# Unread products in TensorE's waits, and a regrouped gate sum, in a one-layer hybrid decoder step

**Profiler page.** One profiled execution on the slowest core, in us unless ns is written; L12 is line 12 of the kernel. 1 busy time (PEld: TensorE's weight loads), 2 busy tenths in 40 slices (PEclk: granted clock), 3 DMA queues, 4 the chain that ended last, 5 costly groups with the idle time before them and its releaser, 6 DMA issues. The chain is left out here.

```text
span 3015.1 us, 50167 instructions
## 1 busy us (share of the span) xinstructions
PE 2846.5 (94%) x20343; PEld 2652.2 (88%) x20343; DVE 2326.9 (77%) x2969; ACT 1179.4 (39%) x1796; POOL 658.0 (22%) x450
## 2 busy tenths in 40 slices
PE   7999999999985888879998999999999999999998
PEld 6947889999864787658888999999999999999998
DVE  6149997996845665568868898989888888888887
ACT  4331222223843111663235555555555333333332
POOL 4553344683631442422410000000000000000000
PEclk9999999999996999869999999999999999999999
DMA  5543334687954010374434666666668765555543
GB/s 194 147 135 93 91 114 118 197 286 221 340 190 138 1 43 1 99 212 123 136 120 134 183 193 185 195 184 202 188 200 278 264 209 201 197 171 196 190 155 108
DMA packets 503428, 499.73 MB, mean 166 GB/s; under 512 B 33834, under 2 KB 438986, under 8 KB 501301
## 3 DMA queue, kind: packets, MB, share of 16 engines
q1 hardware_dynamic: 464336, 423.53, 46.0%
q0 software_dynamic: 12928, 42.02, 3.9%
q10 hardware_dynamic: 25936, 30.98, 3.0%
HBM read 381.13 MB, written 116.52 MB: 165 GB/s over the span
## 5 line engine op out<-in xcount | busy, mean ns | idle before, releaser
L3779 PE MATMUL om_ps<-om_hc,om_ring 128*128 128x272 f32 x5376 | 681.1, 290 | 9.3 <-issue 7.7
L3779 PEld LDWEIGHTS om_ps<-om_hc,om_ring 128*128 128x128 f32 x5376 | 680.0, 189 | 10.4 <-issue 7.8
L3796 PE MATMUL om_ps<-om_hc,om_ring 128*128 128x272 f32 x5376 | 680.6, 289 | 3.8 <-DVE om_ring L3828 3.0
L3796 PEld LDWEIGHTS om_ps<-om_hc,om_ring 128*128 128x128 f32 x5376 | 679.7, 189 | 4.7 <-DVE om_ring L3828 3.6
L4029 ACT ACTIVATE om_ring<-om_late 128x1024 fp32r<-128x1024 f32 x301 | 318.7, 1059 | 384.9 <-PE om_ps L3796 265.0
L3828 DVE TENSOR_TENSOR om_ring<-om_late,om_ring 128x1024 fp32r<-128x1024 f32 x301 | 366.0, 1220 | 72.0 <-ACT om_ring L4029 71.7
L598 PEld LDWEIGHTS pm_ps<-h,w_ring 128*128 128x128 f32 x2688 | 350.3, 190 | 14.7 <-issue 14.6
L598 PE MATMUL pm_ps<-h,w_ring 128*128 128x280 f32 x2688 | 354.9, 293 | 5.1 <-issue 4.1
L538 POOL TENSOR_TENSOR w_ring<-w_raw,w_ring 128x1024 fp32r<-128x1024 f32 (+2 forms) x102 | 233.1, 2308 | 285.0 <-ACT w_ring L641 284.8
L4029 ACT ACTIVATE om_ring<-om_raw 128x1024 fp32r<-128x1024 f32 x155 | 164.1, 1059 | 202.6 <-PE om_ps L3796 122.6
L624 PE MATMUL pm_ps<-w_ring,h 128*128 128x512 f32 (+2 forms) x1152 | 237.9, 365 | 2.7 <-PEq L2791 2.7
(11 more groups left out here) (607 smaller groups left out, 3926.8 us busy)
## 6 DMA issues: line engine op xcount, KB each, us to landing
hid_scratch<-om_x SPq DMA_DIRECT2D x64, 952.0 KB, 7.4
om_hc<-hid_scratch SPq DMA_DIRECT2D x56, 1088.0 KB, 11.5
w_raw<-in_w_in SPq DMA_DIRECT2D x112, 512.0 KB, 3.8
om_late<-in_w_up SPq DMA_DIRECT2D x85, 512.0 KB, 4.9
om_late<-in_w_down SPq DMA_DIRECT2D x85, 512.0 KB, 5.2
om_raw<-in_w_up SPq DMA_DIRECT2D x43, 512.0 KB, 5.1
om_raw<-in_w_down SPq DMA_DIRECT2D x43, 512.0 KB, 5.3
ao_raw<-in_w_out SPq DMA_DIRECT2D x32, 384.0 KB, 3.9
```

Source lines behind the costliest of these rows:

```text
L3779: last = pe.matmul(ps[:, bank_of(q, idx), 0:HM], f32r(ring[:, n % SLOTS, a, P * k:P * (k + 1)]), f32r(hc[:, c, b, k, :]), start=(idx in (0 ...
L3796: last = pe.matmul(ps[:, bank_of(q, idx) + i, 0:HM], w, f32r(hc[:, slot, b, GJ * half + j, :]), start=(idx in (0, 1, 3) and j == a == b == 0),
```

**Old kernel.**

| what | before |
|---|---|
| time, median of 3 (us) | 3023.45 (3023.38 to 3030.76) |
| profiled execution: time, and its span (us) | 3017.14, span 3015.1 |
| mean granted TensorE clock | 0.966 |
| TensorE busy (share of span), instructions | 2846.5 us (94%), 20343 |
| VectorE busy | 2326.9 us (77%) |
| ScalarE busy | 1179.4 us (39%) |
| granted clock at 20 to 40 us | 0.66 |
| at 160 to 180 us | 0.83 |
| at 900 to 920, 920 to 940, 940 to 960 us | 0.50, 0.76, 0.74 |
| at 960 to 980, 980 to 1000 us | 0.60, 0.84 |
| at 1540 to 1560 us | 0.87 |

**Reference program.**

```python
h = rmsnorm(x, g_mix)
qa, ka, va, qi, ki, wi, zb, xbc, dtb, qkv, zc, a_raw, b_raw = split_proj(h @ w_in_l)
...
o_a = attn_fn(q, k, v, qi, ki, wi)              # sparse attention, top-k keys
o_b, ssm_buf, ssm_S = mamba2_mixer(xbc, zb, dtb, ...)   # causal conv, SSD scan, 12 heads
o_c, gdn_buf, gdn_S = gdn_mixer(qkv, zc, a_raw, b_raw, ...)   # causal conv, delta rule, 6 heads
mix = jnp.concatenate([o_a.reshape(Bsz, T, D_A), o_b, o_c], axis=-1)
x = x + mix @ w_out_l
hm = rmsnorm(x, g_mlp)
x = x + jnp.square(jax.nn.relu(hm @ w_up_l)) @ w_down_l
# in both mixers: the gate and its sums in a chunk
dt = jax.nn.softplus((dt_raw + dt_bias).astype(jnp.float32))
cum = jnp.cumsum(dtc * A, axis=1)
w_end = jnp.exp(cum[:, -1:, :] - cum)[..., None]
```

**Modification.** A helper, `keep_busy`, issues a number of f32 products of `ones` with four copies of `ident` (128x128 by 128x512) into a PSUM bank that nobody reads then. It is called 2 and 7 times in the first norm, 8 and 28 times at the end of the two projections, 4 times at the end of `sample_scores`, 5 and 9 times at the beginning and the end of `convolve`, and 6, 14 and 3 times in `output_and_mlp`. In `convolve` the sums of the gates for the four whole tiles are one product each in place of four, and stand two turns later; the nine products with `members` are one; 18 loads that ScalarE issued are 9 there, and 3 on GpSimd. In `scans` the first tile's `scaled_inputs` stands ahead of the first yield.

```diff
...
                 last.then_inc(self.turned, 1)
+        keep_busy(pe, self.sb, self.rstd_ps[0], 2)
         pe.wait_ge(self.inv, 2)
...
         last.then_inc(self.spread, 1)
+        pe.wait_ge(self.evac, 17)
+        keep_busy(pe, self.sb, self.turn_ps[0], 7)
 
...
                     after.tensor(pe, n)
+            pe.wait_ge(evac, first_out[N - 1])
+            keep_busy(pe, sb, bank_of(first_out[N - 1] - 1), 8 if front else 28)
 
...
 QK_TURNS = 12
-LAST3_FROM, GATE_SUMS = 10, 14
+LAST3_FROM, GATE_SUMS = 10, 16
 PIECES = ((10, 13), (13, 17), (17, 22), (0, 6), (6, 10), (22, NCONV))
...
                                     "g_ready", "sums", "cums", "done"))
+        sums_in = sb['gathered'][RING + 8]
         za, wr, sq_ready, summed, root, wend_out = (sem(f"g_{n}") for n in ("za", "wr", "sq_ready", "summed", "root", "wend_out"))
...
             pool.memset(raw[:, :, :], 0.0).then_inc(cleared, 1)
+            pool.dma_start(sb["members"][:, :], consts["c_members"]).then_inc(sums_in, 16)
+            pool.dma_start(sb["upto"][:, :], consts["c_upto"]).then_inc(sums_in, 16)
+            pool.dma_start(sb["same"][:, :], consts["c_same"]).then_inc(sums_in, 16)
             pool.wait_ge(xlast_in, 16)
...
                 act.wait_ge(cleared, 1)
-                for i in range(5):
-                    rows = slice(P * i, P * i + NT[i])
-                    act.dma_start(raw[0:NT[i], i, 0:12], dram["projN"][rows, N_DT:N_DT + 12]).then_inc(raw_in, 16)
-                    act.dma_start(raw[0:NT[i], i, 12:24], dram["projN"][rows, N_A:N_A + 12]).then_inc(raw_in, 16)
+                for at, col in ((0, N_DT), (12, N_A)):
+                    whole = dram["projN"][0:4 * P, col:col + 12].rearrange("(i p) c -> p i c", p=P)
+                    act.dma_start(raw[:, 0:4, at:at + 12], whole).then_inc(raw_in, 16)
+                    act.dma_start(raw[0:TAIL, 4, at:at + 12], dram["projN"][4 * P:TOK, col:col + 12]).then_inc(raw_in, 16)
                 for dst, name, at, n in ((bias, "ssm_dt_bias", 0, 12), (bias, "gdn_dt_bias", 12, 6),
...
                     act.dma_start(dst[:, at:at + n], dram[name][0].partition_broadcast(P)).then_inc(g_par_in, 16)
-                act.dma_start(sb["upto"][:, :], consts["c_upto"]).then_inc(g_par_in, 16)
-                act.dma_start(sb["same"][:, :], consts["c_same"]).then_inc(g_par_in, 16)
-                act.dma_start(sb["members"][:, :], consts["c_members"]).then_inc(g_par_in, 16)
 
...
                 if n == 10:
-                    act.wait_ge(g_par_in, 128)
+                    act.wait_ge(g_par_in, 80)
                     act.activation(rate[:, :], alog[:, :], ACT.Exp).then_inc(rate_ready, 1)
...
                     step(dve.memset(rn[:, :, :], 1.0))
-                    dve.wait_ge(g_par_in, 128)
-                    dve.wait_ge(raw_in, 160)
+                    dve.wait_ge(g_par_in, 80)
+                    dve.wait_ge(raw_in, 64)
                     step(dve.memset(sb["cum"][:, :, :], 0.0))
...
                                                   in1=bc(rate[:, :].unsqueeze(1), [P, 5, 18]), op0=ALU.mult, op1=ALU.mult))
-                    for b in range(9):
-                        ins = dve.tensor_scalar(by_block[0:TAIL, b, :], g[0:TAIL, 4, :], sb["members"][0:TAIL, b:b + 1], None,
-                                                ALU.mult)
-                    ins.then_inc(g_ready, 1)
+                    dve.wait_ge(sums_in, 16 * HA + 48)
+                    dve.tensor_tensor(by_block[0:TAIL, :, :], bc(g[0:TAIL, 4, :].unsqueeze(1), [TAIL, 9, 18]),
+                                      bc(sb["members"][0:TAIL, :].unsqueeze(2), [TAIL, 9, 18]), ALU.mult).then_inc(g_ready, 1)
                     dve.wait_ge(exp_b, 1)
...
             def gate_sums():
+                pe.wait_ge(sums_in, 16 * HA + 48)
                 pe.wait_ge(g_ready, 1)
-                for i in range(5):
-                    m = P * (i == 4)
-                    n = NT[i]
-                    pe.matmul(ps[0:n, i, 0:18], sb["upto"][0:n, m:m + n], g[0:n, i, :], start=True, stop=True)
-                    pe.matmul(ps[0:n, i, 18:36], sb["same"][0:n, m:m + n], g[0:n, i, :], start=True, stop=True)
-                    if i < 4:
-                        pe.matmul(pe_ps[:, i, :], sb["ones"][:, :], g[:, i, :], start=True, stop=True)
-                pe.matmul(pe_ps[:, 4:13, :], sb["ones"][0:TAIL, :], by_block[0:TAIL, :, :], start=True, stop=True
-                          ).then_inc(sums, 1)
+                n = TAIL
+                pe.matmul(ps[:, 0:4, 0:18], sb["upto"][:, 0:P], g[:, 0:4, :], start=True, stop=True)
+                pe.matmul(ps[:, 0:4, 18:36], sb["same"][:, 0:P], g[:, 0:4, :], start=True, stop=True)
+                pe.matmul(pe_ps[:, 0:4, :], sb["ones"][:, :], g[:, 0:4, :], start=True, stop=True)
+                pe.matmul(ps[0:n, 4, 0:18], sb["upto"][0:n, P:P + n], g[0:n, 4, :], start=True, stop=True)
+                pe.matmul(ps[0:n, 4, 18:36], sb["same"][0:n, P:P + n], g[0:n, 4, :], start=True, stop=True)
+                pe.matmul(pe_ps[:, 4:13, :], sb["ones"][0:n, :], by_block[0:n, :, :], start=True, stop=True).then_inc(sums, 1)
 
...
 
+            big_bank = lambda n: big[n % 2][:, :, :].rearrange("p a b -> p (a b)")
+            keep_busy(pe, sb, big_bank(0), 5)
             for n in range(len(TURN_ORDER)):
...
                     gate_sums()
+            pe.wait_ge(copied[len(TURN_ORDER) % 2], len(TURN_ORDER) // 2)
+            keep_busy(pe, sb, big_bank(len(TURN_ORDER)), 9)
 
...
     return ap.broadcast_to(shape)
+def keep_busy(pe, sb, bank, times, width=512):
+    for _ in range(times):
+        pe.matmul(bank[:, 0:width], sb["ones"][:, :], bc(sb["ident"][:, :].unsqueeze(1), [P, width // P, P]),
+                  start=True, stop=True)
 
...
             def inverses():
+                scaled_inputs(0)
                 yield
-                scaled_inputs(0)
                 for i in range(5):
...
             add(N - 1)
+            keep_busy(pe, sb, t_ps[0][:, :, :].rearrange("p a b -> p (a b)"), 4)
 
...
 
+            keep_busy(pe, sb, ps[:, 7, :], 6)
             for t in range(KT):
...
                 for idx in range(7):
+                    if q == 0 and idx == 2:
+                        keep_busy(pe, sb, ps[:, 5, :], 14)
+                    if q == UPS and idx == 0:
+                        keep_busy(pe, sb, ps[:, 5, :], 3)
                     if q < UPS:
...
```

**Effect.** The kernel needs nearly the same time, 0.24% more.

| what | before | after |
|---|---|---|
| time, median of 21 runs (us) | 3027.68 (3016.98 to 3039.0) | 3035.16 (3025.45 to 3042.62) |
| ratio after to before, 95% interval | | 1.0024 (1.0012 to 1.0035) |
| profiled execution: time, span (us) | 3017.14, 3015.1 | 3037.87, 3035.8 |
| mean granted TensorE clock, profiled execution | 0.966 | 0.975 |

The kernel is slower by 0.24%, some 7 us, although TensorE's clock is higher. The two profiled executions differ by 20.7 us; the last experiment shows that much of that difference comes and goes within one program.

What follows compares the result with a forecast made beforehand. TensorE was taken to pace the kernel, with short waits at block changes. The terms, 11 - 8 + 3 - 7 + 4 + 4 = +7 us, were raised to +9 for restart latencies: 3032 us, range 3006 to 3046.

Steps and rivals of the forecast that it cites:

- The price of one product, 0.9 us.: All unread products: a 512-column f32 product takes 1.05 us singly at full clock, an estimated 0.9 us back to back.
- The 28 products at the end of the projection cost 11 us: Block change before the convolution: 28 products take 25 us, until 920, eleven past the next block's start; costs 11 us.
- The convolution gives 8 back: Convolution: the 3.10 us wait and the narrow products behind it shrink, with the clock up afterwards, about 8 us gained.
- ScalarE's freed issues gain little: Convolution's loads: fewer ScalarE issues gain little, because a later strip piece lands no earlier; no size given.
- The 9 products at the end of the convolution overrun by 3, and the scans' first tile gains 7.: Convolution to scans: products overrun the 5.29 us wait by 3; higher clock and earlier q, k scaling give 7 back.
- The MLP: 14 products lose 5 and give 1 back, the 6 and the 3 cost 4.: Output and MLP: 14 products, 12.6 us in a 7.65 us wait, lose 5, regain 1; 6 and 3 overrun about 4.
- The beginning: the 8 and the 4 cost 4 and give 4 back by the clock, the first norm breaks even.: First projection's end and sample_scores: 8 and 4 products overrun by 4 against 4 of clock; first norm breaks even.
- 2 us more for restart latencies: Whole kernel: leaning higher for restart latencies, from the sum of +7 to +9 us.
- The strongest way to the other side: Whole kernel: products cost 0.5 us each, fit every wait, only gains stay, 3000 us; faster by over 0.3% given 0.24.

Runs made afterwards that it cites:

- the last experiment: Kernel before and changed kernel, each unchanged, profiled once more: spans 3020.1 and 3030.2 us; the scans' stretch 220.57 us, and 224.14 in place of 235.44.

**Why the prediction was right, and where its terms were off.**

The prediction was 3032 us beside 3023 before, +9 us; 21 runs of either kernel gave a ratio of 1.0024 (1.0012 to 1.0035), +7 us. The main cause is that the unread products run past the waits that they were put into. With all of them taken out and the rest of the change kept, the kernel took 0.9967 of before (0.9948 to 0.9985): the products cost 17 us, and the rest of the change gains 10. With the products alone added to the kernel before it took 1.0059 of before (1.0037 to 1.008), 18 us more.

- **The price of one product, 0.9 us.** Right: 28 took 24.19 us, 0.86 each. The profile shows each as two instructions of 0.59 us that start 0.43 us apart. The Trainium skill ("FP8 and Floating Point Precision", section "TensorE Precision Notes") says that true FP32 makes four passes through the array. The trace agrees: by an estimate from that, four times 512 columns at 2.4 GHz are 0.853 us.
- **The 28 products at the end of the projection cost 11 us, as no block begins before TensorE is done.** Right: the convolution's first turn, its first four transposes, came 30.91 us after the last projection product, and 19.09 before. All engines meet at the change of block, so the strips could be loaded only from 919.63 on, not from 909.50. With 14 products in place of 28 it was 20.62 us, and the kernel took 0.998 of before (0.9961 to 0.9998), beside 1.0024 with all 28.
- **The convolution gives 8 back: the wait for the gate sums and their narrow products shrink, and the clock is up afterwards.** Near in size: from the first to the last turn it took 47.85 us and then 37.53, 10.3 less, and in a second profile of each kernel 45.96 and 40.17, 5.8 less. This comes with the regrouped sums and their moved loads, not with the products: without any unread product the turns took 38.23 us, and with the products alone 47.69. The clock did come up: the granted clock over the turns was 0.71 before, 0.95 after, and already 0.88 without the products, where TensorE was no longer held up in the middle of the turns; with the products alone it was 0.77. What the products themselves bring there cannot be told from the scatter: the second profile of the changed kernel was granted 0.86 and took longer than the kernel without them. TensorE is busy for 24.02 of the 37.53 us; for the rest it waits, by the timeline mostly for ScalarE and VectorE, which copy each turn out, and for strip loads.
- **ScalarE's freed issues gain little, because a later strip piece lands no earlier.** Right. In the changed kernel ScalarE's first copy came 10.7 us after the first strip load, and 10.2 before, as two of its nine issues took 3.30 and 2.25 us. Without any unread product it came after 8.7 us, so there the freed issues did save 1.5; but TensorE then waited 2.52 us for the strip piece, which let it go on 17.3 us after the first turn (16.7 before).
- **The 9 products at the end of the convolution overrun by 3, and the scans' first tile gains 7.** Right: from the last turn to the first scan product it took 8.02 us in place of 5.29, and the first tile 29.93 in place of 36.69. The earlier scaling of q and k gave 4.2 of it when no product was there, the products 3.9 when they were alone.
- **The MLP: 14 products lose 5 and give 1 back, the 6 and the 3 cost 4.** Near: the 14 delayed the next products by 3.8, the 6 by 3.3, and behind the 3 no loss can be told from the waits that stand there anyway. Without these three groups both delays were gone.
- **The beginning: the 8 and the 4 cost 4 and give 4 back by the clock, the first norm breaks even.** The first norm did: the last products of the first projection started at 148.34 beside 148.41. The 8 and the 4 delayed the second projection by 1.7 us (228.97 beside 227.26). Its end came at 894.31 beside 894.98, but at 896.33 beside 894.96 in the second profiles, so what was left of the delay lies within the scatter.
- **2 us more for restart latencies, on top of a sum of +7.** No run shows this as a term of its own.

What the prediction did not have is the scatter of the scans, which is larger than the whole effect: the changed kernel's scans behind the first tile took 235.44 us in one profile and 224.14 in another, and 220.50 and 220.57 before. Of the 20.7 us by which the two first profiles differ, where the medians differ by 7, 14.9 lie there. Whether the change makes the longer case more frequent stays open. The price of the products does not hang on it: the shortest run was 3025.45 us with them and 3006.58 without.

The strongest way to the other side, that a product costs 0.5 us and fits every wait, did not come about, since a product took 0.86 us. It had counted on a gain of 23 us; without any unread product, so without their cost and without what they do for the clock, the change brings 10.

**What to carry to other kernels.**

Work that only keeps an engine busy has to end before the moment at which the engine could go on, and at a change of block that moment is when the last engine is done, not when the next operand lands: the wait of 19.09 us had 14.5 us ahead of the next block's first load. Count the price of such work from start to start of what follows, not from the length of one instruction. And ask what the stage waits for before buying it clock: the convolution's gain of 8 to 10 us came with the regrouped sums, which took 5 us of TensorE's work and the wait of 3.10 us ahead of it out of the middle of the stage, while unread products around it brought nothing that shows above a scatter of 2 to 3 us.

**What was not expected of the hardware.**

Halving the number of loads that ScalarE issues shortened the time up to its first copy only where the 28 unread products did not stand ahead of it: from the first strip load it was 10.2 us before, 10.7 to 10.9 in three profiles with the 28, and 8.7 and 8.9 without them or with 14. Before, 17 of the 18 issues took 0.33 to 0.64 us each and one 1.16. Of the nine, behind two loads of four tiles each and with three loads issued by GpSimd beside them, two took 3.30 and 2.25 us in the changed kernel; without any unread product one took 3.30 and one 1.01. Why was not tried. And one program's scans were granted 0.88 of TensorE's clock in one execution and 0.92 in another, with 11.3 us between them.
